# Eight dummy matmuls ahead of the weight transposes in four late steps of the head loop

### What does this kernel compute?

```python
def reference(x, mix_norm, w_in, forget_bias, head_norm, w_out, ffn_norm, ...):
    h = x
    for layer in range(DEPTH):
        u = _rmsnorm(h, mix_norm[layer])
        h = h + _token_mixer(u, w_in[layer], forget_bias[layer], head_norm[layer], w_out[layer])
        u = _rmsnorm(h, ffn_norm[layer])
        if layer % 2 == 0:
            h = h + _swiglu(u, ...)
        else:
            h = h + _moe(u, ...)
    return _rmsnorm(h, final_norm)

def _token_mixer(u, w_in, forget_bias, head_norm, w_out):
    proj = jnp.einsum('bsd,de->bse', u, w_in)
    ...
    o = jnp.concatenate([o_dil, o_fox, o_sb], axis=2)
    o = o * lax.rsqrt(jnp.mean(o * o, axis=-1, keepdims=True) + EPS)
    o = o * head_norm.astype(jnp.float32).reshape(N_HEADS, HEAD_DIM)
    return jnp.einsum('bsd,de->bse', o.astype(u.dtype).reshape(B, S, D), w_out)
```

### What does the change do?

In steps 12 to 15 of the head loop, in both layers, TensorE makes eight more matmuls of the 128x128 tile of ones with itself (fp32, 128 columns), into PSUM bank 7, after the step's scores and ahead of the transposes of head s - 2. Their results are never read. A wait ahead of them asks that all query and key projections of the layer are copied out of PSUM.

```diff
                         qk_part(layer, 2 + (s + 1) // 2, (s + 1) % 2)
                     if s == 16:
                         turn_half(3 * layer + 2, 0)
+                    if 12 <= s <= 15:
+                        pe.wait_ge(qk_copied, QK_UNITS * (layer + 1))
+                        keep_warm(8, 7)
                     if 2 <= s < HEADS + 2:
                         flip(s - 2)
                     if s >= 3:
```

### Where does the old version spend its time?

The page is one execution under the profiler, slowest core; times in us unless marked ns, Lnnn a source line. Parts: engine busy times, 40 slices in busy tenths (PEclk is TensorE's granted clock), DMA queues, the critical chain, the costliest instruction groups (busy, mean ns, idle before and its releaser), DMA issues.

```text
span 1275.7 us, 17182 instructions
## 1 busy us (share of the span) xinstructions
PE 1235.6 (97%) x6242; PEld 1045.3 (82%) x6242; DVE 959.9 (75%) x864; ACT 803.7 (63%) x713; POOL 102.7 (8%) x126
## 2 busy tenths in 40 slices
PE   8998999999899989999999999999999999999996
PEld 7997778888679978888888888888888888888885
DVE  4756654445555576889889889989988988989886
ACT  4375343443436544677777777777777777777774
POOL 5111100000020102000000000000000000000000
PEclk9999899999989989999999999999999999999999
DMA  9742245657544324999999999999999999999970
GB/s 320 246 131 99 83 160 187 197 186 244 167 146 164 102 80 154 394 391 392 381 387 392 373 388 382 368 389 380 366 390 382 370 389 377 365 389 381 373 282 35
DMA packets 184559, 362.95 MB, mean 285 GB/s; under 512 B 9540, under 2 KB 64836, under 8 KB 184516
## 3 DMA queue, kind: packets, MB, share of 16 engines
q1 hardware_dynamic: 180340, 347.18, 75.7%
q0 software_dynamic: 4176, 15.21, 3.9%
HBM read 354.49 MB, written 7.86 MB: 284 GB/s over the span
## 4 chain that ended last, share of the span: by engine, by line
PE 91%; DVE 4%; ACT 2%; issue 1%; DMA 1%; POOL 1%; POOLq 0%; DVEq 0%; ACTq 0%
PE psum L1631 28%; PE psum L1633 28%; PE psum L1632 28%; PE psum L1962 1%; PE psum L1658 1%; DVE w_low L1072 1%; PE psum L1761 1%; DMA gain<-in_mix_norm 1%; PE psum L1614 1%; DVE rows L1083 1%; PE psum L1983 0%; ACT w_high L702 0%; PE psum L1696 0%; PE psum L1677 0%; PE psum L1698 0%
## 5 line engine op out<-in xcount | busy, mean ns | idle before, releaser
L1072 DVE TENSOR_TENSOR w_low<-raw,w_high 128x2048 fp32r<-128x2048 f32 x281 | 643.9, 2293 | 159.0 <-ACT w_high L702 158.9
L702 ACT ACTIVATE w_high<-raw 128x2048 fp32r<-128x2048 f32 x281 | 538.7, 1918 | 176.4 <-PE psum L1633 176.2
L1631 PE MATMUL psum<-w_high,act_high 128*128 128x512 f32 x1008 | 402.3, 399 | 3.3 <-DVE act_low L1090 3.3
L1633 PE MATMUL psum<-w_high,act_low 128*128 128x512 f32 x1008 | 395.8, 393 | 0.0
L1632 PE MATMUL psum<-w_low,act_high 128*128 128x512 f32 x1008 | 395.4, 392 | 0.0
L1631 PEld LDWEIGHTS psum<-w_high,act_high 128*128 128x128 f32 x1008 | 191.2, 190 | 41.5 <-DVE act_low L1090 3.8
L1633 PEld LDWEIGHTS psum<-w_high,act_low 128*128 128x128 f32 x1008 | 191.0, 189 | 41.2
L1632 PEld LDWEIGHTS psum<-w_low,act_high 128*128 128x128 f32 x1008 | 191.2, 190 | 38.0
L1631 PE MATMUL psum<-w_high,hid_high 128*128 128x512 f32 x440 | 171.9, 391 | 3.5 <-DVE hid_low L1506 2.0
L1633 PE MATMUL psum<-w_high,hid_low 128*128 128x512 f32 x440 | 171.4, 390 | 0.0
L1632 PE MATMUL psum<-w_low,hid_high 128*128 128x512 f32 x440 | 171.3, 389 | 0.0
(11 more groups left out here) (235 smaller groups left out, 924.9 us busy)
## 6 DMA issues: line engine op xcount, KB each, us to landing
raw<-in_moe_w_gate SPq DMA_DIRECT2D x72, 1024.0 KB, 8.6
raw<-in_moe_w_up SPq DMA_DIRECT2D x72, 1024.0 KB, 9.4
raw<-in_moe_w_down SPq DMA_DIRECT2D x70, 1024.0 KB, 9.2
raw<-in_w_in SPq DMA_DIRECT2D x24, 1024.0 KB, 8.6
raw_more<-in_moe_w_down SPq DMA_DIRECT2D x18, 1024.0 KB, 8.7
raw<-in_dense_w_gate SPq DMA_DIRECT2D x22, 512.0 KB, 3.9
raw<-in_dense_w_up SPq DMA_DIRECT2D x22, 512.0 KB, 4.8
raw<-in_dense_w_down SPq DMA_DIRECT2D x11, 1024.0 KB, 4.9
```

The costliest lines, as they stand in the source:

```text
L702: act.activation(w_high[:, split, :], raw_of(slot), ACT.Copy).then_inc(high_done, 1)
L1072: dve.tensor_tensor(w_low[:, split, :], raw_of(slot), w_high[:, split, :].bitcast(F32), ALU.subtract).then_inc(low_done, 1)
L1631: pe.matmul(dst, lhs_high, rhs_high, start=first, stop=False)
L1633: return pe.matmul(dst, lhs_low, rhs_high, start=False, stop=last)
```

### How fast was the old version?

| | |
|---|---|
| Time, median of 3 runs | 1274.28 us (1273.43 to 1275.62) |
| The profiled execution's own time | 1277.61 us |
| Its span | 1275.7 us |
| TensorE matmuls busy | 1235.6 us (97%) |
| VectorE busy | 959.9 us (75%) |
| ScalarE busy | 803.7 us (63%) |
| Chain that ended last | TensorE 91%, VectorE 4%, ScalarE 2% |
| Mean granted TensorE clock | 0.99 |
| Granted clock at 125 to 150 us and at 450 to 475 us | 0.86 each |

### What was expected?

It took the chain through ScalarE's copies, and TensorE's low clock in output projection, to bound the time: 1.0 us delay - 3.0 us gain, less 0.5, about -1.5 us a layer, -3.0 in all: 1271.4 us, range 1268.4 to 1275.2.

### Did it help?

The kernel needs nearly the same time, 0.40% more.

The changed kernel takes 1280.51 us (median of 6 runs, 1277.74 to 1281.63), the kernel before 1274.41 us (6 runs, 1273.43 to 1275.71). The ratio is 1.0040, with a 95% interval of 1.0030 to 1.0051: the change makes the kernel slower, by about 5 to 6 us.

What follows compares the result with a forecast made beforehand.

Steps and rivals of the forecast that it cites:

- TensorE is slow at the start of the output projection because its clock is low there, and that costs 3.0 us a layer where it happens: First output projection and last value matmuls, each layer: twelve slow matmuls lose 12 x 0.20 + 0.6 = 3.0 us.
- 0.5 us taken off for waits: Output projection, each layer: 0.5 us less gain where the slow time was already waiting for the next operands.
- Eight dummies cost 1.7 us: Head loop steps 12 to 15: eight dummies at some 0.21 us each cost 1.7 us, 6.8 us a layer.
- The chain is pushed back by 1.0 us a layer: End of head loop: step 15's transposes come 1.0 us late for ScalarE, so output projection starts about 1.0 us late.
- The remaining gap is short, and the clock holds at 1.00: Ahead of the output projection: the gap left is short and the clock is expected to hold at 1.00.
- The clock may fall at another place because everything has moved: Place unnamed: clock falls elsewhere, leaving the 1.0 to 1.7 us a layer delay alone, 1277 us; slower given 0.16.
- the way to the other side: Clock falls in the remaining gap or elsewhere; delay of 1.0 to 1.7 us a layer stands alone, 1277 us; slower 0.16.

### Why was the prediction wrong?

The prediction was about 3 us faster, 1271.4 us; the kernel takes 5 to 6 us more than before. The main cause is in two parts. First, the dummies outrun the idle time that they were to fill, so TensorE itself holds up the end of each head loop, 1.5 us a layer. Second, in a routing stage that the change doesn't touch, TensorE's clock now falls to its lower level, which makes the stage 2.7 us longer. The gain that was to pay for the first, a clock that holds through the output projections, came only in part, since the clock still fell there.

The account, from two traces of each kernel, in us (an output projection's first three parts are counted from its start to the transposes behind them):

| Stage | before | before, again | changed | changed, again |
|---|---|---|---|---|
| Layer 1, step 12's scores to output projection | 17.71 | 17.68 | 19.21 | 19.21 |
| Layer 1, first three parts of output projection | 10.65 | 8.30 | 9.90 | 9.64 |
| Layer 2, step 12's scores to output projection | 17.66 | 17.65 | 19.21 | 19.21 |
| Layer 2, first three parts of output projection | 10.67 | 10.62 | 9.85 | 9.68 |
| Routing result to first expert matmul | 6.09 | 6.10 | 8.84 | 8.78 |
| Sum | 62.78 | 60.35 | 67.01 | 66.52 |

By the means of the two traces, the loops lose 3.1 us, the output projections gain 0.6 us and the routing stage loses 2.7 us: 5.2 us in all. The ratio of 1.0040 says 5.1 us, but that the two agree so well is in part luck. The spans of the same traces (1275.7 and 1272.9 us before, 1277.8 and 1277.7 us changed) differ by 3.4 to 3.5 us in the mean, because the rest of the kernel is about 1.8 us shorter in the changed ones. Of this, 1.0 us lies ahead of the first layer's step 12, where the change does nothing (111.58 and 111.41 us, against 110.21 and 110.78 us). Most of the runs that make the medians have no trace.

Thirty-two dummies a layer are 7.2 us of TensorE work. The two gaps in the steps around them held 3.0 us of idle time, and all four gaps from step 12's scores to the output projection 5.0 us (1.27, 1.76, 1.48 and 0.47). So TensorE becomes what the end of the loop waits for, by 1.5 us a layer. And the clock they were meant to hold falls all the same. The gaps left behind the dummies bear on that: with eight more dummies a layer in them the clock stayed at 1.00 in both layers' output projections, which took 8.3 us, the routing stage took 6.04 us, and the kernel took 1274.37 us beside 1275.27 us for the kernel before. That is one trace, and the difference from the kernel before is within the spread; that from the change, 5.6 us by the ratios, is not.

Point by point:

- *TensorE is slow at the start of the output projection because its clock is low there, and that costs 3.0 us a layer where it happens.* The mechanism was right, and so was the net price. Without the fall the first three parts take 8.30 us instead of 10.65, 2.35 us less, beside a forecast of 3.0 us with 0.5 us taken off for waits. The slow value matmuls ahead of them cost nothing: the loop took 17.71 us with them and 17.68 us without, as TensorE then waited 0.39 us for VectorE instead. But the fall doesn't stand there in every run: in a second trace of the kernel before, the clock fell 6 us earlier in the first layer, within the idle stretch, where it cost TensorE's chain nothing.
- *Eight dummies cost 1.7 us.* Measured 1.79 us, 0.22 us each. The price was better than its working: it was read from score matmuls of 128 and 256 columns in 0.87 us, which is 0.29 us for each 128, or 0.24 us by the 0.71 us until the next instruction started, and not 0.21 us.
- *The chain is pushed back by 1.0 us a layer.* This term was mis-sized: 1.50 to 1.56 us. ScalarE's copy of step 15's transposes started 13.34 us after step 12's scores (123.55 less 110.21 us) instead of 11.83 us (123.41 less 111.58), which is 1.51 us late, and it waited 0.63 us for TensorE. The path, TensorE's transposes late for ScalarE, was right. But the delay doesn't come from the dummies ahead of steps 12 and 13 alone, with those ahead of steps 14 and 15 falling into idle time: with the dummies in steps 14 and 15 alone the loop stayed at 17.70 us, with those in steps 12 and 13 alone at 17.85 us. All four push it, since each pair finds idle time and the two together outrun it.
- *The remaining gap is short, and the clock holds at 1.00.* This is the step that failed. TensorE still waited for 0.50 and 0.47 us ahead of value matmuls of 64 columns and for 0.39 us ahead of the output projection, and the clock was at 0.50 for 3.4 us in both layers. So the change got back 0.8 us of the 2.4 us in each output projection of the first trace, not all, and beside the second trace's first layer it lost 1.3 to 1.6 us. This step alone turned the sign: an estimate from these numbers is 1.5 - 2.4 us, or 0.9 us less a layer, had the clock held, and by the means above the loops and output projections together are 2.5 us longer.
- *The clock may fall at another place because everything has moved.* This stood in the prediction as the way to the other side, with a small chance; no place was named, and of its own it was put at nothing, since the 1277 us for this case held only the delay of 1.0 to 1.7 us a layer. It came, in the routing stage, at 2.7 us. In all three traces with all four groups in the second layer and nothing else filled, the stage took 8.8 to 8.9 us; in two traces of the kernel before, and with the dummies in the first layer alone, in steps 14 and 15 alone, in steps 12 and 13 alone, or with the gaps filled, it took 6.0 to 6.1 us. With the dummies in the second layer alone the kernel took 1278.40 us, with those in the first layer alone 1276.61 us, beside 1275.27 us for the kernel before.

What is open: why the routing stage, whose instructions nobody touched, tips in just these kernels. TensorE has little to do there too (eight matmuls of 8 columns for each token block, and later 0.46 us of waiting), so a small shift may decide; the runs show the association, in two traces of the kernel before and of the changed one and in one trace of each other kernel, not the mechanism. With the dummies in the second layer alone, three of ten runs (1276.11 to 1276.87 us) were about 1.2 us or more below the other seven (1278.06 to 1279.06 us), so the fall may not come in every execution. Putting a dummy ahead of each of eight routing matmuls of the changed kernel took the fall away there and shortened the stage by 0.96 us in sum, but the median, 1280.04 us beside 1279.42 us for the plain change, shows no gain.

The Trainium skill, on its page "TensorE: Matmul & The Clock Gate", section "What's actually happening", says that the window over which the clock gate judges TensorE's activity runs freely and isn't reset when a kernel starts. The traces fit that without proving it: one and the same kernel had its first mixer's fall before 122 us in one execution and after 126 us in another. By the same page's section "HAM oscillation — how this bites in real kernels", low clock costs half of the time for which it lasts. Here 3.4 us at the lower level cost 1.6 us (9.90 against 8.32 us) and 6.8 us cost 2.7 us in the routing stage. The first is close to an estimate by that section's half, 1.7 us; the second is less than the estimate of 3.4 us, and in part of that stretch (0.46 us) TensorE waited for VectorE anyway.

### What carries over to other kernels?

Before filling a thin stretch, one in which TensorE has little to do, to hold its clock, add up the idle time of the whole stretch and give each gap no more filler than it has. Filler in front of a step that isn't waiting pushes the engine back until later idle time takes it up: 3.6 us of it cost 0.2 us here, 7.2 us of it, with 3.0 us of idle time around it, 1.5 us. Look to the last gaps ahead of the heavy work as well: while they stayed the clock fell, and with them filled too it held. Whether filling them alone is enough was not run. And follow the granted clock over the whole trace, not only where the change acts, with two traces of each kernel, since a fall can move to another thin stage and one execution may be a lucky or unlucky one.

### What did the runs show of the hardware?

- The clock can fall to 1.2 GHz though no single gap is long: in the changed kernel TensorE had no idle time from 110 to 126 us, then three gaps of 0.39 to 0.50 us around matmuls of 64 columns (busy for 1.17 and 1.46 us of the two windows of 2 us from 126 to 130 us), and its granted clock was 0.92 in the second of these and 0.50 from 130 to 132 us.
- Where the clock fell next to an output projection in the ten traces, it stayed low for 3.4 us in layers with all four groups of dummies, and for 6.8 to 6.9 us in all others but one (3.4 us, second layer, dummies in steps 14 and 15 alone).
- Executions of one kernel spread over 3.5 us, and part of that is where the clock falls in relation to the work: the first three parts of the first output projection of the same kernel took 10.65 us in one and 8.30 us in another.
